# The last feed-forward group of a diffusion layer, its second product made in three pieces

**Profiler page.** The page is one execution under the profiler, slowest core; times in us unless marked ns, Lnnn a source line. Parts: engine busy times, 40 slices in busy tenths (PEclk is TensorE's granted clock), DMA queues, the critical chain, the costliest instruction groups (busy, mean ns, idle before and its releaser), DMA issues.

```text
span 704.6 us, 12939 instructions; the slowest of 8 cores (689.5 to 704.6 us)
## 1 busy us (share of the span) xinstructions
PE 585.7 (83%) x4265; PEld 359.0 (51%) x4265; DVE 318.8 (45%) x703; ACT 302.8 (43%) x640; POOL 39.9 (6%) x84
## 2 busy tenths in 40 slices
PE   0076576876889796896999999999999999999994
PEld 0053242344434453443556666666666667666661
DVE  4845465442447666765453253243234215325223
ACT  4134556757347644655344234234334415423222
POOL 7030010001010000100110000000000000000000
PEclk9999878879989899998999999999999999999998
DMA  7999970598773033274999810001001001001001
GB/s 157 172 167 217 162 184 1 91 129 148 173 122 138 1 61 78 79 163 67 156 171 169 156 60 2 1 4 59 1 0 62 1 1 61 1 1 61 1 1 60
DMA packets 15278, 58.83 MB, mean 83 GB/s; under 512 B 3196, under 2 KB 4976, under 8 KB 11248
## 3 DMA queue, kind: packets, MB, share of 16 engines
q0 software_dynamic: 9504, 48.32, 36.6%
q1 hardware_dynamic: 5712, 9.70, 5.0%
HBM read 86.80 MB, written 6.95 MB: 133 GB/s over the span
## 4 chain that ended last, share of the span: by engine, by line
PE 63%; DMA 13%; DVE 10%; issue 6%; ACT 5%; POOL 1%; DVEq 0%; ACTq 0%; POOLq 0%
PE ps L782 21%; PE ps L768 21%; DMA w_u_bf<-w_u 5%; PE ps L660 5%; DMA w<-w_ff 4%; DMA wmB<-w_mod 4%; PE ps L593 3%; PE ps L459 2%; PE ps L587 2%; PE ps L508 1%; PE ps L702 1%; PE ps L605 1%; DVE otmp L1479 1%; PE ps L719 1%; PE ps L706 1%
## 5 line engine op out<-in xcount | busy, mean ns | idle before, releaser
L768 PE MATMUL ps<-h2T,w 128*128 128x256 bf16 x1536 | 197.0, 274 | 3.5 <-ACT rl L1066 1.4
L782 PE MATMUL ps<-w,hid 128*128 128x512 bf16 x768 | 192.2, 379 | 0.0
L768 PEld LDWEIGHTS ps<-h2T,w 128*128 128x128 bf16 x1536 | 149.8, 98 | 58.8 <-issue 5.8
L1548 DVE TENSOR_TENSOR hid<-rl 128x256 bf16<-128x256 f32 x192 | 80.8, 424 | 183.7 <-ACT rl L1066 176.5
L1066 ACT ACTIVATE rl<-ps 128x256 f32<-128x256 f32 x192 | 73.5, 384 | 191.6 <-PE ps L768 183.2
L782 PEld LDWEIGHTS ps<-w,hid 128*128 128x128 bf16 x768 | 73.5, 98 | 56.2
L1050 ACT ACTIVATE PT<-ps 128x1024 bf16<-128x1024 f32 x56 | 56.1, 1019 | 15.3 <-PE ps L702 14.6
L660 PE MATMUL ps<-w_o_bf,catT 128*128 128x512 bf16 x192 | 49.8, 408 | 1.8 <-DVE otmp L1479 1.2
L660 PEld LDWEIGHTS ps<-w_o_bf,catT 128*128 128x128 bf16 x192 | 19.7, 104 | 23.2 <-issue 7.3
L1479 DVE TENSOR_TENSOR otmp<-ps,G_a 128x512 f32<-128x512 f32 x24 | 16.5, 690 | 31.2 <-ACT junk L999 31.2
L449 PE MATMUL ps<-sT,wmA 128*128 128x2 bf16 x128 | 4.2, 165 | 31.6 <-DMA wmA<-w_mod 15.6
(11 more groups left out here) (259 smaller groups left out, 666.2 us busy)
## 6 DMA issues: line engine op xcount, KB each, us to landing
w<-w_ff POOLq DMA_DIRECT2D x16, 1024.0 KB, 17.7
wmB<-w_mod POOLq DMA_DIRECT2D x8, 1024.0 KB, 11.9
wmA<-w_mod POOLq DMA_DIRECT2D x4, 1024.0 KB, 23.4
xfP<-xp POOLq DMA_DIRECT2D x8, 512.0 KB, 12.2
xfS<-xs POOLq DMA_DIRECT2D x4, 512.0 KB, 10.9
xfO<-xs POOLq DMA_DIRECT2D x4, 512.0 KB, 28.5
w_o_bf<-w_o POOLq DMA_DIRECT2D x1, 2048.0 KB, 17.8
x<-xs POOLq DMA_DIRECT2D x4, 512.0 KB, 10.5
```

Of the source, the lines that this page charges most:

```text
L768: mm = pe.matmul(b.ap[:, 0:256], w1[fc // 4][:, kc, (fc % 4) * 128:(fc % 4 + 1) * 128], h2T[sg % 2][:, kc, :], start=kc == 0, stop=kc == 7)
L782: mm = pe.matmul(b.ap, hid[r][:, i * 128:(i + 1) * 128], w2[fc // 4][:, fc % 4, half * 512:(half + 1) * 512], start=fc == 0, stop=fc == 31)
L1548: dve.tensor_tensor(out=hid[n % NH][:, :], in0=rl[fc % 2][:, :], in1=rl[fc % 2][:, :], op=ALU.mult).then_inc(hid_dve.mark((sg, fc)))
```

**Old kernel.**

| | before |
|---|---|
| time, median of 3 runs | 699.15 us (697.94 to 699.71) |
| the profiled execution | 705.61 us; span of its slowest core 704.6 us |
| spans of the eight cores | 689.5 to 704.6 us |
| TensorE, matmul | 585.7 us busy, 83% |
| VectorE; ScalarE | 318.8 us, 45%; 302.8 us, 43% |
| chain that ended last | TensorE 63%, DMA 13%, VectorE 10% |
| granted clock of TensorE, 400 us to the last matmul | 1.00 |

**Task.**

```python
def _rms(x, g):
    xf = x.astype(jnp.float32)
    y = xf * lax.rsqrt(jnp.mean(jnp.square(xf), axis=-1, keepdims=True) + EPS)
    return (y * g.astype(jnp.float32)).astype(x.dtype)
...
    h = _rms(x, p['g_ffn_pre']) * (1.0 + scale_f) + shift_f
    f = jnp.square(jax.nn.relu(h @ p['w_ff1'])) @ p['w_ff2']   # 1024 -> 4096 -> 1024
    x = x + gate_f * _rms(f, p['g_ffn_post'])
```

**Change tried.** In group 5 the 32 hidden tiles are all kept, in `hid_last`, which lies where `x1` 0 to 3 were; VectorE waits once for the stores of those. Steps 0 to 31 add only the first tile's share of the second product (`Q[4]`, `Q[5]`). Then `Q[6]` is made, 32 matmuls, and then `Q[7]`, 32 matmuls. The tail is done for each tile by itself, with its own sum, Ln and Exp; the last tile's square and gate wait for their own bank each, and it is stored in two halves.

```diff
@@ -240,6 +240,8 @@
     NH = 6
     hid = [put("O", 14 + 0.5 * i, "hid%d" % i, [128, 256], BF16) for i in range(2)]
     hid += [put("W", 0.5 * i, "hid%d" % (i + 2), [128, 256], BF16) for i in range(4)]
+
+    hid_last = [put("S" if i < 16 else "V", (6 if i < 16 else 0) + 0.5 * (i % 16), "hidl%d" % i, [128, 256], BF16) for i in range(32)]
     junk2 = put("T", 8, "junk2", [128, 512], BF16)
     junk3 = put("T", 8, "junk3", [128, 1024], BF16)
     xn2f = xn2[:, :, :].rearrange("p t d -> p (t d)").bitcast(F32)
@@ -267,6 +269,7 @@
     nkr_out = sig("nkr_out")
     w1_in = [sig("w1_%d_in" % i) for i in range(8)]
     w2_in = [sig("w2_%d_in" % i) for i in range(8)]
+    y_first_out = sig("y_first_out")
     y_out = sig("y_out")
     silu_act = sig("silu_act")
     rope_act = sig("rope_act")
@@ -768,6 +771,17 @@
                 mm = pe.matmul(b.ap[:, 0:256], w1[fc // 4][:, kc, (fc % 4) * 128:(fc % 4 + 1) * 128], h2T[sg % 2][:, kc, :], start=kc == 0, stop=kc == 7)
             mm.then_inc(b.full.mark(("f1", sg, fc)))
 
+        def ff2_last(fc, i, halves):
+
+            pe.wait_ge(*hid_dve.at((5, fc)))
+            for half in halves:
+                b = Q[4 + 2 * i + half]
+                if fc == 0:
+                    claim(b, ("f2", 5))
+                mm = pe.matmul(b.ap, hid_last[fc][:, i * 128:(i + 1) * 128], w2[fc // 4][:, fc % 4, half * 512:(half + 1) * 512], start=fc == 0, stop=fc == 31)
+                if fc == 31:
+                    mm.then_inc(b.full.mark(("f2", 5)))
+
         def ff2(sg, fc):
             r = (sg * 32 + fc) % NH
             if fc == 0:
@@ -799,9 +813,19 @@
                 if sg + 1 < 6 and 14 <= fc < 22:
                     prep_tr(sg + 1, fc - 14, F[fc % 2])
                 if fc >= NH - 1:
-                    ff2(sg, fc - (NH - 1))
+                    if sg < 5:
+                        ff2(sg, fc - (NH - 1))
+                    else:
+                        ff2_last(fc - (NH - 1), 0, (0, 1))
             for fc in range(32 - (NH - 1), 32):
-                ff2(sg, fc)
+                if sg < 5:
+                    ff2(sg, fc)
+                else:
+                    ff2_last(fc, 0, (0, 1))
+
+        for half in range(2):
+            for fc in range(32):
+                ff2_last(fc, 1, (half,))
 
 
     def act_program(act):
@@ -1066,7 +1090,7 @@
             act.activation(out=rl[fc % 2][:, :], in_=b.ap[:, 0:256], func=AF.Relu).then_inc(b.out_act.mark(("f1", sg, fc)))
 
         def tail_square(sg, b):
-            act.wait_ge(*Q[7].full.at(("f2", sg)))
+            act.wait_ge(*Q[4 + b if sg == 5 else 7].full.at(("f2", sg)))
             if b == 0 and sg:
                 act.wait_ge(*tail_dve.at(("ss", sg - 1)))
             if b:
@@ -1097,9 +1121,13 @@
                         prep_stats(sg + 1)
                     if 14 <= fc < 22:
                         prep_tr(sg + 1, fc - 14, F[fc % 2])
-        for b in range(4):
-            tail_square(5, b)
-        tail_rstd(5)
+        for i in range(2):
+            tail_square(5, 2 * i)
+            tail_square(5, 2 * i + 1)
+            act.wait_ge(*tail_dve.at(("ss", 5, i)))
+            if i == 0:
+                act.wait_ge(*tail_dve.at(("y", 4, 3)))
+            ln_exp(stat[:, 70 + i:71 + i], stat[:, 68 + i:69 + i], D, ("J", 5, i))
 
 
     def dve_program(dve):
@@ -1542,10 +1570,13 @@
         def ff1(sg, fc):
             n = sg * 32 + fc
             dve.wait_ge(*F[2 + fc % 2].out_act.at(("f1", sg, fc)))
-            if n >= NH:
+            if sg == 5:
+                if fc == 0:
+                    dve.wait_ge(*y_first_out.at("y"))
+            elif n >= NH:
                 p = divmod(n - NH, 32)
                 dve.wait_ge(*Q[7].full.at(("f2", p[0]) if p[1] == 31 else ("f2step",) + p))
-            dve.tensor_tensor(out=hid[n % NH][:, :], in0=rl[fc % 2][:, :], in1=rl[fc % 2][:, :], op=ALU.mult).then_inc(hid_dve.mark((sg, fc)))
+            dve.tensor_tensor(out=(hid_last[fc] if sg == 5 else hid[n % NH])[:, :], in0=rl[fc % 2][:, :], in1=rl[fc % 2][:, :], op=ALU.mult).then_inc(hid_dve.mark((sg, fc)))
 
         def tail_tmp(sg, b):
             hdead = h2T[sg % 2][:, :, :].rearrange("p k n -> p (k n)").bitcast(F32)
@@ -1566,7 +1597,9 @@
 
         def tail_add(sg, b):
             i = b // 2
-            if b == 0:
+            if sg == 5:
+                dve.wait_ge(*stats_act.at((("J", 5, i), "rstd")))
+            elif b == 0:
                 dve.wait_ge(*stats_act.at((("J", sg), "rstd")))
             dve.wait_ge(*Q[4 + b].out_dve.at(("f2", sg)))
             dve.scalar_tensor_tensor(out=x1[2 * sg + i][:, half(b)], in0=tail_tmp(sg, b), scalar=stat[:, 70 + i:71 + i], in1=x1[2 * sg + i][:, half(b)], op0=ALU.mult, op1=ALU.add).then_inc(
@@ -1588,11 +1621,13 @@
                     tail_add(sg - 1, 2 * (fc - 4) + 1)
                 if sg + 1 < 6 and fc == 10:
                     prep_stats(sg + 1)
-        for b in range(4):
-            tail_gate(5, b)
-        tail_sum(5)
-        for b in range(4):
-            tail_add(5, b)
+        for i in range(2):
+            tail_gate(5, 2 * i)
+            dve.wait_ge(*tail_act.at((5, 2 * i + 1)))
+            dve.tensor_tensor(out=stat[:, 68 + i:69 + i], in0=stat[:, 64 + 2 * i:65 + 2 * i], in1=stat[:, 65 + 2 * i:66 + 2 * i], op=ALU.add).then_inc(tail_dve.mark(("ss", 5, i)))
+            tail_gate(5, 2 * i + 1)
+            tail_add(5, 2 * i)
+            tail_add(5, 2 * i + 1)
 
 
     def pool_program(pool):
@@ -1738,9 +1773,15 @@
             for i in range(2):
                 s = 2 * sg + i
                 dst = ys[s * 128:(s + 1) * 128, :] if s < 4 else yp[(s - 4) * 128:(s - 3) * 128, :]
-                sp.wait_ge(*tail_dve.at(("y", sg, 2 * i + 1)))
-                sp.dma_start(out=dst, in_=x1[s][:, :]).then_inc(y_out.mark(s, 16), 16)
-        sp.wait_ge(*y_out.at(11))
+                if s == 11:
+                    for half in range(2):
+                        c = slice(half * 512, (half + 1) * 512)
+                        sp.wait_ge(*tail_dve.at(("y", sg, 2 + half)))
+                        sp.dma_start(out=dst[:, c], in_=x1[s][:, c]).then_inc(y_out.mark("y", 16), 16)
+                else:
+                    sp.wait_ge(*tail_dve.at(("y", sg, 2 * i + 1)))
+                    sp.dma_start(out=dst, in_=x1[s][:, :]).then_inc((y_first_out if s < 4 else y_out).mark("y", 16), 16)
+        sp.wait_ge(*y_out.at("y"))
         sp.wait_ge(*nckv_out.at("P1"))
         sp.wait_ge(*nkr_out.at("P1"))
```

**Forecast.** TensorE was taken as full in the last group, with a 10.5 us tail behind its last matmul. Issuing the last store 4.3 us sooner plus 0.2 us for its smaller size gave 4.5 us off: 694.6 us, range 693.3 to 696.2.

**Effect.** Faster: a run takes 0.59% less time than it did.

| | before | after |
|---|---|---|
| time, median of 11 runs | 699.54 us | 696.82 us |
| ratio of the times, 95% interval | 1 | 0.9941 (0.9921 to 0.996) |
| the profiled execution | 705.61 us | 691.78 us |
| span of its slowest core | 704.6 us | 690.3 us |
| first matmul of the last group to the last, core 0 | 56.20 us | 56.21 us |

The ratio leaves out runs in which one die ran at a lower clock, the median does not; by the ratio the changed kernel takes 699.54 x 0.9941 = 695.4 us, 4.1 us less (2.8 to 5.5).

The account below looks back on a forecast made before the run.

Parts of the forecast that it names:

- TensorE's last matmul stays where it was: End of the last feed-forward group: count and shapes of TensorE's instructions are kept, so its last matmul stays near 694.05 us.
- The first tile's tail, and the square and gate of the second tile's first half: Last group: all this work is hidden under the second tile's 64 matmuls, 13.8 us; third bank done 6.9 us early.
- one square with its read: Behind the last matmul: one square with its accumulator read remains, 694.19 to 694.98 us.
- 1.06 us from the sum to the first add: Behind the last matmul: sum, Ln and Exp take 1.06 us from the sum's start to the first add.
- 1.41 for two adds: End of the tail: two adds from 696.04 to 697.45 us, where the last store had been issued at 701.8.
- The last gate: Last tile's tail: the last gate, 0.69 us, fits under the 1.06 us of sum, Ln and Exp.
- A last store of 256 KB in place of 512: Kernel's end: halving the last store, whose 512 KB landed in 2.6 us, saves 0.2 us.
- the shorter step: Last group's start: a step shrinks from 1.73 to 1.30 us; VectorE's queued squares and adds clear without holding TensorE.
- The way to slower: Last group: relu and square can't follow, all 27 steps stay at 1.73 us, total 706.3 us; chance of slower 0.02.
- 27 x 0.43: Cost in the slower case: 27 steps each 0.43 us longer than hoped, given as 11.7 us.
- 64 x 0.217: Second tile's 64 matmuls at 0.217 us each, given as 13.8 us of cover for the first tile's tail and store.

**Why the prediction was right, and which of its terms was off.**

The prediction was 694.6 us, 4.5 less than the 699.15 it started from; by the ratio the changed kernel takes 695.4 us, 4.1 less than before (2.8 to 5.5). **The main cause of the gain is that the first tile's squares, gates, adds and store, which used to stand behind the last matmul, run beneath the matmuls of the second tile.** The tail behind the last matmul went from 10.5 to 5.6 us on every core, 4.9 less. The early tail of the first tile gives 3.8 of these 4.9 us alone: with the second tile in one piece and one whole store, the stretch from the group's first matmul to the end took 62.96 us in place of 66.74. That the 4.5 us of the prediction came so near the 4.1 is in part luck, as one of its terms was 0.4 us too small and the timed gain is smaller than what left the tail.

- TensorE's last matmul stays where it was, as the matmuls are the same. Right: first to last matmul of the group is 56.20 us before and 56.21 after. With the new order alone and the old tail, the kernel took 699.39 us beside 698.98, ratio 1.0005 (0.998 to 1.0029).
- The first tile's tail, and the square and gate of the second tile's first half (the third bank), fit under the 64 matmuls of the second tile. Right: the first tile's store is issued 9.6 us before the end of the last matmul, and the third bank's gate ends 5.3 us before it.
- Behind the last matmul stay one square with its read, 1.06 us from the sum to the first add, and 1.41 for two adds, so the last store is issued 4.3 us sooner. Right: the square to the sum is 0.79 us, the sum to the first add 1.02, and from the last matmul to the last store's issue it is 3.43 us in place of 7.75, so 4.3 less. The last gate, 0.69 us, ended before the first add.
- A last store of 256 KB in place of 512 gives 0.2 us. This term was too small. The half lands in 2.1 us, the whole tile in 2.6 (2.6 to 2.7 with the change and a whole last store); with the whole store put back alone the tail was 6.2 us against 5.6. So the term was worth 0.5 to 0.6 us, and 4.9 us left the tail and not 4.5. The Trainium skill, "DMA: Bandwidth & Descriptors", section "Anatomy of one DMA — SWDGE (gpsimd) path", has a fixed cost near 2.0 us and a part that goes with the bytes at 436 GB/s; for 256 KB less its moving part gives 0.6 us, as an estimate from that page. This case's 0.5 to 0.6 us agrees with the moving part. The whole landing does not: by the page's sum 512 KB would take 3.2 us, and these stores, issued from SyncE, took 2.6; the measured one holds here.
- At the group's start, where VectorE still has the tail of the group before, the shorter step doesn't hold TensorE. Right: TensorE waited there once, 0.29 us, in both kernels.
- The way to slower, that relu and square can't follow the shorter step (706.3 us), did not come: with the tail of the group before done, ScalarE was idle 0.92 us ahead of each relu, of a step of 1.30. Two products of the prediction are rounded off by 0.1 us: 27 x 0.43 is 11.6 and not 11.7, and 64 x 0.217 is 13.9 and not 13.8 (at the 0.216 us of the trace it is 13.8). Neither enters the forecast.
- Making the second tile's two halves one after the other (the third piece) was worth 0.55 us by itself and not a whole square with its read (0.8): with the two banks side by side the first square may start one matmul, 0.22 us, before the last. This did not enter the sum, which took the change as a whole.

Why the timed gain (4.1, with the early first tile alone 2.1) is below what left the tail (4.9, and 3.8): the time is that of the slowest core, and the start of the last group scatters by 9 to 15 us over the cores before any changed instruction. The mean over the eight cores is steadier: 693.1 us for the kernel before (19 runs, standard error 0.2), 692.9 with the order alone (0.3), 689.9 with the early first tile alone (0.3), 688.2 for the change (8 runs of an earlier series, 0.5): 0.2, 3.2 and 4.9 us less. Against the 4.9 and 3.8 us of the traces these means are within two of their errors, while the timed ratio of the early first tile (at most 3.5 us) just misses them.

Two things in the same runs bear on the rest. Take each kernel's stretch from group start to end (66.74, 66.75, 62.96, 61.82 us) from its mean: the last group then starts at 626.3, 626.2, 626.9 and 626.4 us on average, an estimate, so nothing ahead of the group moved by more than twice the errors (0.2 to 0.5). And the slowest core's span stood 4.7 us above the mean of the eight in the kernel before (standard error 0.2), 5.4 with the early first tile alone (0.4) and 5.5 in the change (0.4), but also 5.4 with the order alone (0.6), which gained nothing; this distance hides 0.7 to 0.9 us of the gain. That the shorter tail explains the gain is shown. Whether the wider distance is chance stays open, and so does what makes the cores start the group at different times.

**What to carry to other kernels.**

In this kernel the work behind the last matmul was paid in full, so order the last group by output, not by contraction: if its inner tiles can be kept, the first outputs are finished early and only the last bank's chain is left. The order alone gained nothing (ratio 1.0005); each part of the tail must also wait only for its own bank. Look for what is dead by then to hold the tiles; here they took the place of outputs already stored. Cut the last transfer as well, and price each cut from the landings of its own sizes: a piece was worth 0.55 us, a halved store 0.6 us, against 3.8 us for the first tile.

**What the runs showed of the hardware.**

- A 512 KB store landed in 2.6 to 2.7 us by the median of its line (the longest in 3.9), one of 256 KB in 2.0 to 2.1: half the bytes took away 0.5 to 0.6 us, so about 1.5 us of the 2.1 do not go with the size (an estimate, by the difference of the two).
- The 64 matmuls of 128x512 behind each other ran at 0.216 us each (16.42 us for the last 76 of the changed kernel), as in the block of 24 before (5.19 us), whether they fill one bank or alternate between two.
- The first square after a matmul started 0.13 to 0.14 us behind the end of the one that filled its bank, in every kernel here; the ends of matmuls are modelled by the profile.
